# First stage of a hybrid recurrent/MoE layer: modulation product turned round, its units shared by two engines, another load order, projection begun among the units

## The chip, the cores and the metric

The kernel runs on one core of a Trainium2 chip. The time is the device time of one execution in microseconds; a measurement is the median of a few executions. The profiled execution has a time of its own beside the span of its trace.

## What is computed

The layer takes 1024 latent tokens `x` and 256 context tokens `ctx`, each of 1024 channels. This is the part that the change touches:

```
mod = silu(c) @ ada_w + ada_b                    # c: 1024, ada_w: 1024 x 6144; the same with c_ctx
sh1, sc1, ... = split(mod, 6)
h_lat = rmsnorm(x, norm1_g) * (1 + sc1) + sh1    # 1024 x 1024
h_ctx = rmsnorm(ctx, norm1_g) * (1 + csc1) + csh1
... = split(h_lat @ w_in), split(h_ctx @ w_in)   # w_in: 1024 x 2560
```

Behind it come a gated linear recurrence and a gated short convolution over the projections, an output projection, a router, a mixture of 32 experts (top 2 of the 8 experts in one of 4 groups), and a last norm. All of it is float32; the large products are made of three products of split operands (`hi*hi + hi*lo + lo*hi`).

## The kernel before, in words

Each engine has a program of its own and runs it in written order; semaphores (`wait_ge`, `then_inc`) tie the programs together. No scheduler moves anything.

The first stage makes `h_hi`/`h_lo` (1024 tokens) and `hc_hi`/`hc_lo` (256 context tokens), both with channels on the partitions, from `x_all`, in which tokens are on the partitions.

- **Loads.** SyncE loads the needed third of `ada_w` in eight pieces of 1 MB (`ada1`), then the first two pieces of `w_in` (`w`), into a ring of three buffers `piece`; a piece is loaded when the one three places ahead of it has been used (`mv_done` for a modulation piece). Between them stand the halves of `x` (2 MB each), the context (1 MB) and eight small tables of parameters (`prm`).
- **Norm.** ScalarE squares and sums rows (`squares`, L1139), VectorE makes the reciprocals (`roots`), and rows of `x_all` are scaled by VectorE (first half of `x`, L1486) and by ScalarE (`scale_rows`, L1131).
- **Modulation.** `modulation(q)` (L766) multiplies piece `q` by `silu_c` on TensorE: `silu_c` (2 columns) is the stationary operand and 256 columns of the weights stream by it, 8 products per piece. The result is two rows; VectorE copies them out (`mod_rows`, L1432), TensorE turns them into columns (`turn_mod`, L777), and VectorE makes scale `mod_a` and shift `mod_s` from them (`mod_cols`).
- **Units.** A unit is one block of 128 channels of one group of tokens (groups: tokens 0 to 511, 512 to 1023, context): 24 units. `turn(u)` (L790) transposes it on TensorE into a bank of PSUM, 4 blocks of 128x128 for a latent unit and 2 for a context unit; `unit_h` on VectorE (L1460) scales and shifts it into `h_tmp`, `unit` on ScalarE (L1151) rounds it into the `hi` part, and `unit_l` on VectorE (L1470) subtracts for the `lo` part.
- **Projection.** `main_tile(n)` makes 128 output channels for all tokens: for each of 8 blocks `j` of input channels two groups of three products of 512 columns (L752 to L754), 48 in all, and 24 of 256 columns for the context where it is needed. The weights are split by ScalarE (`split`, L1157) and GpSimd (`low`, L626). Tile 0 is entered when units 0 to 17 are turned, and turns the last six between its products.
- **Behind it.** Tile 1 follows tile 0 at once. VectorE computes eight small columns of coefficients from `lam` (L1510 to L1533), then a convolution over tile 0's result (`conv_first`, `conv_second`, L1547 and L1537), which the first gate product (L863, after tile 1) needs. SyncE loads the gate weights after GpSimd has zeroed their buffer, and the third `w` piece behind them.

## Time and profile before

| | |
|---|---|
| three runs | 1136.39, 1141.71, 1142.74 us, median 1141.71 us |
| profiled execution | 1136.4 us, span of its trace 1134.6 us |
| busy in the span | TensorE 94%, VectorE 81%, ScalarE 56%, GpSimd 22% |
| start of the first modulation product | 6.92 us |
| start of projection tile 0, of tile 1 | 64.15 us, 81.54 us |

All times of rows count from the start of the span. PE is a product on TensorE, PEld a load of its stationary operand (which overlaps products), SPq a transfer issued by SyncE. A float32 product with a plain operand has two records in the trace, each with a load of its own, so that a piece's 8 products of before are 16 records; a transposition, and each of the three products of a split pair, has one. PEclk is the granted clock of TensorE: 1.00 is 2.4 GHz, 0.50 is 1.2 GHz. The busy share says little of this stage, as an engine that waits inside a run of products can count as busy; starts of instructions say more.

### The profile page before, as it was taken

To read this page: it belongs to the slowest core of one execution; us is meant where nothing else is said; L and a number is where in the kernel's file an instruction comes from. 1 tells how busy PE (TensorE), PEld (TensorE's weight loads), DVE (VectorE), ACT (ScalarE), POOL (GpSimd) and SP (SyncE) were. 2 spreads that over 40 slices of the span, in tenths; PEclk is the share of its full clock that TensorE was granted. 3 is DMA by queue.
4 is the path that set the end of the run, shared out by engine and by line. 5 is a ranking of instruction groups with operands and counts; after the bars stand their busy time and mean duration, and the time that the engine had idled before them with its cause. 6 is when DMAs were issued, how large, how long until landed. Compare 5 with 4: busy or idle time off the path is not lost.

```text
span 1134.6 us, 13839 instructions
## 1 busy us (share of the span) xinstructions
PE 1064.6 (94%) x4874; PEld 842.5 (74%) x4874; DVE 916.4 (81%) x884; ACT 635.9 (56%) x571; POOL 255.0 (22%) x213
## 2 busy tenths in 40 slices
PE   6899898798999899989999999999999999999966
PEld 2466675476888688887888888888888888888842
DVE  2664867977979844677999999999999999999937
ACT  4545596682111321145767777676777767777714
POOL 0031123223312100012352313223231322313210
PEclk8999998899999999989999999999999999999988
DMA  9522111032473643259999999999999999999549
GB/s 336 185 61 75 38 38 62 14 111 75 149 240 133 248 150 119 93 196 371 423 419 374 388 387 374 379 386 379 375 389 389 378 383 379 387 387 383 204 165 393
DMA packets 73868, 295.38 MB, mean 260 GB/s; under 512 B 12678, under 2 KB 47590, under 8 KB 61543
## 3 DMA queue, kind: packets, MB, share of 16 engines
q1 hardware_dynamic: 64184, 277.58, 64.6%
q0 software_dynamic: 9504, 16.80, 3.9%
q8 instruction: 23, 0.38, 0.2%
q10 hardware_dynamic: 144, 0.52, 0.1%
q14 instruction: 13, 0.11, 0.0%
HBM read 283.33 MB, written 29.36 MB: 276 GB/s over the span
## 4 chain that ended last, share of the span: by engine, by line
PE 79%; DVE 7%; DMA 5%; ACT 5%; issue 3%; SPq 1%; POOL 1%; POOLq 0%; DVEq 0%; ACTq 0%
PE main L752 12%; PE main L753 12%; PE main L754 12%; PE lat L752 11%; PE lat L754 10%; PE lat L753 10%; PE main L1025 3%; PE lat L863 2%; PE b L1055 1%; DMA fin_y<-y_d 1%; PE b L908 1%; DMA x_all<-in_x 1%; DMA m_d<-m_row 1%; SPq L454 1%; DVE i_h L1589 1%
## 5 line engine op out<-in xcount | busy, mean ns | idle before, releaser
L1712 DVE TENSOR_TENSOR w_lo<-raw,w_hi 128x2048 fp32r<-128x2048 f32 x192 | 428.7, 2286 | 19.5 <-ACT w_hi L1293 19.5
L1293 ACT ACTIVATE w_hi<-raw 128x2048 fp32r<-128x2048 f32 x192 | 353.5, 1910 | 4.7 <-PE lat L754 4.5
L752 PE MATMUL lat<-w_hi,xT_hi 128*128 128x512 f32 x512 | 206.0, 402 | 2.6 <-DVE xT_lo L1949 2.6
L754 PE MATMUL lat<-w_hi,xT_lo 128*128 128x512 f32 x512 | 200.3, 391 | 0.0
L753 PE MATMUL lat<-w_lo,xT_hi 128*128 128x512 f32 x512 | 199.5, 390 | 0.0
L685 POOL DMA_INDIRECT y_d<-y_e,id_now x32 | 67.5, 2110 | 351.3 <-DVE y_e L1964 349.6
L752 PE MATMUL main<-h_hi,ws_hi 128*128 128x512 f32 x320 | 129.7, 405 | 4.5 <-POOL ws_lo L626 4.3
L753 PE MATMUL main<-h_lo,ws_hi 128*128 128x512 f32 x320 | 125.7, 393 | 0.0
L754 PE MATMUL main<-h_hi,ws_lo 128*128 128x512 f32 x320 | 125.6, 393 | 0.0
L752 PEld LDWEIGHTS lat<-w_hi,xT_hi 128*128 128x128 f32 x512 | 96.5, 188 | 29.2 <-DVE w_lo L1712 7.7
L754 PEld LDWEIGHTS lat<-w_hi,xT_lo 128*128 128x128 f32 x512 | 96.1, 188 | 21.0
L753 PEld LDWEIGHTS lat<-w_lo,xT_hi 128*128 128x128 f32 x512 | 96.3, 188 | 18.2
L626 POOL TENSOR_TENSOR ws_lo<-piece,ws_hi 128x1024 fp32r<-128x1024 f32 x20 | 52.8, 2642 | 235.3 <-ACT ws_hi L1157 235.3
L752 PE MATMUL main<-w_hi,hT_hi 128*128 128x512 f32 x256 | 102.7, 401 | 2.6 <-issue 2.6
L754 PE MATMUL main<-w_hi,hT_lo 128*128 128x512 f32 x256 | 100.9, 394 | 0.0
L753 PE MATMUL main<-w_lo,hT_hi 128*128 128x512 f32 x256 | 100.9, 394 | 0.0
L1328 ACT ACTIVATE xT_hi<-main 128x1024 fp32r<-128x1024 f32 x32 | 32.9, 1028 | 76.4 <-PE main L1025 76.4
L752 PEld LDWEIGHTS main<-h_hi,ws_hi 128*128 128x128 f32 x320 | 60.7, 190 | 17.6 <-POOL ws_lo L626 4.7
L754 PEld LDWEIGHTS main<-h_hi,ws_lo 128*128 128x128 f32 x320 | 60.8, 190 | 13.2
L753 PEld LDWEIGHTS main<-h_lo,ws_hi 128*128 128x128 f32 x320 | 60.9, 190 | 12.3
L1334 ACT ACTIVATE s_act<-lat 128x512 f32<-128x512 f32 x32 | 19.2, 599 | 88.7 <-PE lat L754 88.7
L752 PEld LDWEIGHTS main<-w_hi,hT_hi 128*128 128x128 f32 x256 | 48.6, 190 | 12.3 <-issue 2.8
(300 smaller groups left out, 1657.9 us busy)
## 6 DMA issues: line engine op xcount, KB each, us to landing
raw<-in_exp_w_gate SPq DMA_DIRECT2D x32, 2048.0 KB, 14.2
raw<-in_exp_w_up SPq DMA_DIRECT2D x32, 2048.0 KB, 16.2
raw<-in_exp_w_down SPq DMA_DIRECT2D x32, 2048.0 KB, 15.4
piece<-in_ada_w SPq DMA_DIRECT2D x24, 1024.0 KB, 5.3
piece<-in_w_in SPq DMA_DIRECT2D x10, 1024.0 KB, 5.8
fin_y<-y_d SPq DMA_DIRECT2D x8, 1024.0 KB, 12.0
x_all<-in_x SPq DMA_DIRECT2D x2, 2048.0 KB, 9.9
piece<-in_w_out SPq DMA_DIRECT2D x4, 1024.0 KB, 6.0
```

What stands on the lines that cost most here:

```text
L454: sp.dma_start(prm[at:at + n, :], src).then_inc(S["params_in"], 16)
L626: pool.tensor_tensor(ws_lo[n % 2][:], tile_weights(n), ws_hi[n % 2][:], ALU.subtract).then_inc(S["m_lo"], 1)
L685: pool.indirect_dma_start(out=y_d, out_offset=bass.IndirectOffsetOnAxis(ap=id_now[b.par][:].bitcast(U32), axis=0), in_=y_e[b.par][:], in_o ...
L752: pe.matmul(out_ap, a[0], b[0], start=first, stop=False)
L753: pe.matmul(out_ap, a[0], b[1], start=False, stop=False)
L754: return pe.matmul(out_ap, a[1], b[0], start=False, stop=last)
L863: mm = pe.matmul(lat[:, part, :], w, xc[:, LAT + 512 * part:LAT + 512 * part + 512], start=True, stop=True)
L1025: mm = pe.transpose(main[:, 0, P * j:P * j + P], x_e[b.par][:, j:D:KT], ident[:])
L1293: act.activation(w_hi[k][:], raw[c.slot][:, UNIT * hf:UNIT * hf + UNIT], ACT.Copy).then_inc(S["hi_done"], 1)
L1328: act.activation(xT_hi[:].rearrange("p j n -> p (j n)"), main[:, 0, :], ACT.Copy).then_inc(S["xh_set"], 1)
L1334: act.activation(s_act[:], lat[:, 0, :], ACT.Silu).then_inc(S["silu_e"], 1)
L1712: dve.tensor_tensor(w_lo[k][:], raw[c.slot][:, UNIT * hf:UNIT * hf + UNIT], w_hi[k][:], ALU.subtract)\
```

## The change

The operands of the modulation product change places: a 128x128 block of the weights is now stationary and the 2 columns of `silu_c` stream, 16 products per piece (2 blocks of output columns by 8 blocks `j`), 32 records. The result stands in columns at once, in `b6` or `b7`: `mod_rows`, `turn_mod` and the tile `mod_row` are gone. Units are ordered anew (context last) and use four buffers `h_tmp` and four banks (two of `lat`, two of `main[:, 1]`); the odd units' scale and shift is done by ScalarE (new `unit_h` there), the even ones' by VectorE. Four rows of the second group and the context are scaled by ScalarE and two by VectorE. The first half of `x` is loaded ahead of all pieces; the parameters are issued by ScalarE; the first `w` piece is loaded ahead of the last two modulation pieces. Modulation runs two pieces at a time, and tile 0 of the projection is entered after 12 units: its blocks `j` 0 to 3, then pieces 6 and 7 and four units, then `j` 4 to 7 and the context units. `low(0)` goes to VectorE; GpSimd zeroes the gate weights' buffer after the paddings and only when all units are done.

```diff
-        h_tmp = place("h_tmp", [P, 2, 512], F32, aT)
+        h_tmp = place("h_tmp", [P, 4, 512], F32, aT)
         squared = place("squared", [P, D], F32, aT + 8 * K)
-        mod_row = place("mod_row", [2, 2, PIECE], F32, aT + 12 * K)
...
-        kinds = [("ada1", i + w * N_ADA1 // 2) for i in range(N_ADA1 // 2) for w in range(2)]
+        ada1 = [("ada1", i + w * N_ADA1 // 2) for i in range(N_ADA1 // 2) for w in range(2)]
+        kinds = ada1[:N_ADA1 - 2] + [("w", 0)] + ada1[N_ADA1 - 2:]
...
-        units = [(g, 2 * k + i) for k in range(KT // 2) for g in range(3) for i in range(2)]
+        units = [(0, j) for j in range(4)] + [(1, j) for j in range(4)]
+        units += [(g, j) for k in (4, 6) for g in range(2) for j in (k, k + 1)] + [(2, j) for j in range(KT)]
+        N_LAT = 2 * KT
 
         def bank(u):
-            if u >= 18:
-
-                return main[:, 1, 512 * (u % 2):512 * (u % 2) + 512]
-            return main[:, (u % 4) // 2, 512 * (u % 2):512 * (u % 2) + 512]
+            return lat[:, u % 2, :] if u % 4 < 2 else main[:, 1, 512 * (u % 2):512 * (u % 2) + 512]
...
+            sp.dma_start(x_all[:, 0:4, :], x_rows[:, 0:4, :]).then_inc(S["x0_in"], 16)
             load_piece(0)
-            sp.dma_start(x_all[:, 0:4, :], x_rows[:, 0:4, :]).then_inc(S["x0_in"], 16)
             load_piece(1)
-            rows_in("conv_w", A["rnn_conv_w"][0].rearrange("k (c p) -> (k c) p", p=P))
-            rows_in("conv_b", A["rnn_conv_b"][0].rearrange("(c p) -> c p", p=P))
-            rows_in("ba", A["rg_ba"][0].rearrange("d (c p) -> (d c) p", p=P))
-            rows_in("bx", A["rg_bx"][0].rearrange("d (c p) -> (d c) p", p=P))
-            rows_in("lam", A["rg_lambda"][0].rearrange("d (c p) -> (d c) p", p=P))
-            rows_in("sc_w", A["sc_conv_w"][0].rearrange("k (c p) -> (k c) p", p=P))
-            rows_in("g1n", A["norm1_g"][0].rearrange("(c p) -> c p", p=P))
-            rows_in("ada_b", A["ada_b"][0, 0:2 * D].rearrange("(c p) -> c p", p=P))
             sp.dma_start(x_all[:, 4:8, :], x_rows[:, 4:8, :]).then_inc(S["x1_in"], 16)
             load_piece(2)
+            load_piece(3)
             sp.dma_start(x_all[:, 8:10, :], A["ctx"][0].rearrange("(t p) d -> p t d", p=P)).then_inc(S["xc_in"], 16)
-            for n in range(3, N_ADA1 + 2):
+            for n in range(4, N_ADA1 + 2):
...
             def modulation(q):
 
-                piece_wait(pe, q)
-                if q >= 2:
-                    pe.wait_ge(S["mrow_set"], q - 1)
-                for j in range(KT):
-                    mm = pe.matmul((b6, b7)[q % 2][0:2, 0:PIECE], silu_c[:, j:2 * KT:KT], piece[q % RING][:, j, :],
-                                   start=(j == 0), stop=(j == KT - 1))
-                mm.then_inc(S["mv_done"], 1)
-
-            def turn_mod(q):
-
-                pe.wait_ge(S["mrow_set"], q + 1)
-                if q >= 2:
-                    pe.wait_ge(S["mod_set"], q // 2)
+                pn = piece_no[ada1[q]]
+                piece_wait(pe, pn)
+                if q >= 4:
+                    pe.wait_ge(S["mod_set"], q // 2 - 1)
                 for h in range(2):
                     at = 2 * (2 * (q % 2) + h)
-                    mm = pe.transpose(lat[:, (q // 2) % 2, at:at + 2], mod_row[:, q % 2, P * h:P * h + P], ident[0:2, 0:2])
-                mm.then_inc(S["mrow_turned"], 1)
+                    for j in range(KT):
+                        mm = pe.matmul((b6, b7)[q // 2 % 2][:, at:at + 2], piece[pn % RING][:, j, P * h:P * h + P],
+                                       silu_c[:, j:2 * KT:KT], start=(j == 0), stop=(j == KT - 1))
+                mm.then_inc(S["mv_done"], 1)
 
             def turn(u):
 
                 g, j = units[u]
                 t0, nt, _ = groups[g]
 
-                pe.wait_ge(S["xs0_set" if g == 0 else "xs_set"], (4, 4, 6)[g])
+                pe.wait_ge(S["xs_set_v"], 4 if g == 0 else 6)
+                if g:
+                    pe.wait_ge(S["xs_set"], 2 if g == 1 else 4)
                 if u >= 4:
-
-                    pe.wait_ge(S["unit_h"], u - 1 if u >= 18 else u - 3)
+                    h_ready(pe, u - 4)
                 for t in range(nt):
                     mm = pe.transpose(bank(u)[:, P * t:P * t + P], x_all[:, t0 + t, P * j:P * j + P], ident[:])
                 mm.then_inc(S["turned"], 1)
 
             pe.wait_ge(S["silu_set"], 1)
-            modulation(0)
             pe.wait_ge(S["params_in"], 8 * 16)
             pe.transpose(lat[:, 1, 0:NROWS], prm[0:NROWS, :], ident[0:NROWS, 0:NROWS]).then_inc(S["params_turned"], 1)
+            pe.wait_ge(S["params_set"], 1)
+            modulation(0)
             modulation(1)
-            turn_mod(0)
-            turn_mod(1)
             turn(0)
             turn(1)
-            modulation(2)
             turn(2)
             turn(3)
+            modulation(2)
             modulation(3)
-            turn(4)
-            turn(5)
-            turn_mod(2)
-            turn_mod(3)
-            for k in range(1, KT // 2 - 1):
-                for u in range(6 * k, 6 * k + 3):
-                    turn(u)
-                modulation(2 * k + 2)
-                for u in range(6 * k + 3, 6 * k + 6):
-                    turn(u)
-                modulation(2 * k + 3)
-                turn_mod(2 * k + 2)
-                turn_mod(2 * k + 3)
+            for u in range(4, 8):
+                turn(u)
+            modulation(4)
+            modulation(5)
+            for u in range(8, 12):
+                turn(u)
 
             def main_tile(n, slot, uses, with_ctx):
 
                 pe.wait_ge(S["m_lo"], n + 1)
                 if uses is not None:
                     pe.wait_ge(free[slot], uses)
+                elif slot:
+                    h_ready(pe, len(units) - 2)
+                    h_ready(pe, len(units) - 1)
                 w = (ws_hi[slot], ws_lo[slot])
                 for j in range(KT):
                     if n == 0:
-                        if j >= KT - 2:
-                            pe.wait_ge(S["unit_lo"], len(units))
-                        else:
-
-                            turn(6 * 3 + j)
-                            pe.wait_ge(S["unit_lo"], 6 * (j // 2) + 6)
+                        if j == 4:
+                            modulation(6)
+                            modulation(7)
+                            for u in range(12, N_LAT):
+                                turn(u)
+                        if j == KT - 1:
+                            for u in range(N_LAT, N_LAT + 4):
+                                turn(u)
+                        pe.wait_ge(S["unit_lo"], max(i for i, (g, ju) in enumerate(units) if ju == j and g < 2) + 1)
                     for h in range(2):
...
+                    if n == 0:
+                        for u in range(N_LAT + 4, len(units)):
+                            turn(u)
                     for j in range(KT):
+                        if n == 0:
+                            pe.wait_ge(S["unit_lo"], N_LAT + j + 1)
...
+            def unit_h(u):
+                g, j = units[u]
+                t0, nt, s = groups[g]
+                act.wait_ge(S["turned"], u + 1)
+                act.wait_ge(S["mod_set"], j // 2 + 1)
+                if u >= 4:
+                    act.wait_ge(S["unit_lo"], u - 3)
+                act.activation(h_tmp[:, u % 4, 0:P * nt], bank(u)[:, 0:P * nt], ACT.Identity, scale=mod_a[:, s, j:j + 1],
+                               bias=mod_s[:, s, j:j + 1]).then_inc(S["unit_h_a"], 1)
+
+            def unit_pair(u):
+                unit_h(u + 1)
+                unit(u)
+                unit(u + 1)
...
-            unit(0)
-            unit(1)
-            scale_rows(1)
+            unit_pair(0)
+            scale_rows(1, 6)
+            for u in (2, 4, 6):
+                unit_pair(u)
+            split(0)
+            unit_pair(8)
+            unit_pair(10)
+            split(1)
             squares(2)
-            unit(2)
-            unit(3)
-            scale_rows(2)
-            for u in range(4, 18):
-                unit(u)
-            split(0)
-            for u in range(18, len(units)):
-                unit(u)
-            split(1)
+            unit_pair(12)
+            unit_pair(14)
+            scale_rows(2, 8)
+            for u in range(N_LAT, len(units), 2):
+                unit_pair(u)
...
-            mod_rows(0)
...
+            unit_h(0)
             roots(1)
-            mod_rows(2)
-            unit_run(2, 4)
+            dve.wait_ge(S["rstd_set"], 2)
+            scale_row(4)
+            scale_row(5)
+            unit_l(0)
+            mod_cols(1)
+            unit_h(2)
+            unit_l(1)
+            unit_l(2)
+            unit_h(4)
+            unit_l(3)
+            unit_l(4)
+            unit_h(6)
+            unit_l(5)
+            unit_l(6)
+            dve.wait_ge(S["m_hi"], 1)
+            dve.tensor_tensor(ws_lo[0][:], tile_weights(0), ws_hi[0][:], ALU.subtract).then_inc(S["m_lo"], 1)
+            mod_cols(2)
+            unit_h(8)
...
```

TensorE at the head of its program. Before (L766 is a modulation product, L796 the parameters' transposition, L777 `turn_mod`, L790 `turn`):

```order
L766 MATMUL b<-piece_96,silu_c 2x256 x8
L796 MATMUL lat<-ident,prm 128x80
L766 MATMUL b<-piece_97,silu_c 2x256 x8
L777 MATMUL lat<-ident,mod_row 128x2 x4
L790 MATMUL main<-ident,x_all 128x128 x8
L766 MATMUL b<-piece_98,silu_c 2x256 x8
L790 MATMUL main<-ident,x_all 128x128 x8
L766 MATMUL b<-piece_96,silu_c 2x256 x8
```

The same place now (L761 is the modulation product, L776 `turn`):

```order
L781 MATMUL lat<-ident,prm 128x80
L761 MATMUL b<-silu_c,piece_95 128x2 x16
L761 MATMUL b<-silu_c,piece_96 128x2 x16
L776 MATMUL lat<-ident,x_all 128x128 x8
L776 MATMUL main<-ident,x_all 128x128 x8
L761 MATMUL b<-silu_c,piece_97 128x2 x16
L761 MATMUL b<-silu_c,piece_95 128x2 x16
L776 MATMUL lat<-ident,x_all 128x128 x8
```

Where single pieces stood between eights of transpositions, two pieces (32 products, 64 records) now stand together, then 16 transpositions.

SyncE at the head of its program. Before:

```order
L472 DMA piece_96<-in_ada_w 128x8x256
L475 DMA x_all<-in_x 128x4x1024
L472 DMA piece_97<-in_ada_w 128x8x256
L454 DMA prm<-in_rnn_conv_w 16x128
```

The same place now:

```order
L473 DMA x_all<-in_x 128x4x1024
L471 DMA piece_95<-in_ada_w 128x8x256
L471 DMA piece_96<-in_ada_w 128x8x256
L476 DMA x_all<-in_x 128x4x1024
L471 DMA piece_97<-in_ada_w 128x8x256
```

The first half of `x` has passed the first piece, and the parameters have left this queue.

## Rows read from the trace of the kernel before

**Rows 1.** By stretch: length, busy PE, PEld, DVE, ACT, POOL (instructions), PEclk, DMA share, GB/s.
```profile
23.00:64.00 41.00, 33.26 (x176) 16.85 (x176) 28.44 (x57) 22.16 (x37) 2.34 (x1) 0.95 0.62 203
64.00:82.00 18.00, 17.84 (x93) 14.80 (x92) 12.33 (x26) 7.56 (x12) 5.90 (x10) 0.92 0.10 22
```

**Rows 2.** The chain of waits, its share by engine.
```profile
PE 79%; DVE 7%; DMA 5%; ACT 5%; issue 3%; SPq 1%; POOL 1%; POOLq 0%; DVEq 0%; ACTq 0%
```

**Rows 3.** Timeline of TensorE, three modulation pieces: start, length, instruction, count [idle before].
```profile
6.92 6.16 PE L766 MATMUL b<-piece,silu_c 128*2 128x256 f32 x16 [3.89 <-DMA piece<-in_ada_w]
...
24.92 3.62 PE L766 MATMUL b<-piece,silu_c 128*2 128x256 f32 x16
...
33.87 4.65 PE L766 MATMUL b<-piece,silu_c 128*2 128x256 f32 x16
```

**Rows 4.** Timeline of TensorE elsewhere: small products, each with a whole load.
```profile
403.20 1.96 PE L908 MATMUL b<-w_route,mT 128*128 128x40 f32 x16
...
502.40 3.62 PE L1012 MATMUL main<-blk_gate,slot_hot 128*128 128x32 f32 x16 [1.66 <-DVE blk_gate L1883]
```

**Rows 5.** The stretches around them, columns as in rows 1.
```profile
486.60:490.00 3.40, 3.40 (x26) 3.11 (x25) 2.05 (x8) 0.00 (x0) 0.00 (x0) 1.00 0.00 0
...
503.60:507.00 3.40, 3.40 (x17) 3.40 (x17) 3.15 (x2) 0.21 (x1) 1.64 (x1) 0.50 0.32 130
```

**Rows 6.** Timeline of TensorE, transpositions of the first stage.
```profile
39.87 1.53 PE L790 MATMUL main<-ident,x_all 128*128 128x128 f32 x12
...
63.38 1.11 PE L790 MATMUL main<-ident,x_all 128*128 128x128 f32 x4 [1.99 <-POOL ws_lo L626]
```

**Rows 7.** Timeline of TensorE, projection tile 0, its context part, tile 1, first gate.
```profile
65.58 0.63 PE L752 MATMUL main<-h_hi,ws_hi 128*128 128x512 f32 x1
66.00 0.63 PE L753 MATMUL main<-h_lo,ws_hi 128*128 128x512 f32 x1
...
67.70 0.39 PE L754 MATMUL main<-h_hi,ws_lo 128*128 128x512 f32 x1
67.93 0.40 PE L752 MATMUL main<-h_hi,ws_hi 128*128 128x512 f32 x1
...
78.67 0.28 PE L752 MATMUL b<-hc_hi,ws_hi 128*128 128x256 f32 x1
...
81.54 0.40 PE L752 MATMUL main<-h_hi,ws_hi 128*128 128x512 f32 x1
...
95.32 1.88 PE L863 MATMUL lat<-xc,gate_w 128*128 128x512 f32 x4
```

**Rows 8.** Timeline, the first instructions that waited for x and the parameters.
```profile
11.96 1.06 ACT L1139 ACTIVATE squared<-x_all 128x1024 f32<-128x1024 f32 x1 [8.46 <-DMA x_all<-in_x]
...
16.56 0.40 PE L796 MATMUL lat<-ident,prm 80*128 80x80 f32 x1 [3.48 <-DMA prm<-in_ada_b]
...
20.94 1.06 ACT L1139 ACTIVATE squared<-x_all 128x1024 f32<-128x1024 f32 x1 [2.68 <-DMA x_all<-in_x]
```

**Rows 9.** Timeline of VectorE, then of ScalarE: the steps of a unit.
```profile
23.22 0.41 DVE L1432 COPY mod_row<-b 2x256 f32<-2x256 f32 x1 [1.90 <-PE b L766]
...
24.66 1.53 DVE L1460 TENSOR_SCALAR h_tmp<-main,mod_a,mod_s 128x512 f32<-128x512 f32 x2 [0.23 <-PE main L790]
26.51 1.29 DVE L1470 TENSOR_TENSOR h_lo<-h_tmp,h_hi 128x512 fp32r<-128x512 f32 x2 [0.32 <-ACT h_hi L1151]
...
25.87 1.13 ACT L1151 ACTIVATE h_hi<-h_tmp 128x512 fp32r<-128x512 f32 x2
```

**Rows 10.** Timeline of VectorE and SyncE behind the units.
```profile
75.67 0.98 DVE L1510 TENSOR_SCALAR spt<-prmT 128x8 f32<-128x8 f32 x1
...
83.08 0.95 DVE L1547 TENSOR_SCALAR xc<-xr_pad,prmT 128x1283 f32<-128x1283 f32 x1 [1.18 <-ACT xr_pad L1237]
84.06 6.93 DVE L1537 SCALAR_TENSOR_TENSOR xc<-xr_pad,prmT,xc 128x1283 f32<-128x1283 f32 x3
...
84.08 0.39 SPq L472 DMA_DIRECT2D piece<-in_w_in x1
```

More of the change, by code:

```diff
@@ L631, in y_low @@
                 pool.tensor_tensor(y_lo[tile][:], src[:], y_hi[tile][:], ALU.subtract).then_inc(S["ylo_set"], 1)
-            low(0)
-            pool.wait_ge(S["turned"], len(units))
+            low(1)
             own.did(pool.memset(w_route[:], 0.0))
+            pool.wait_ge(S["c_set"], 1)
             own.did(pool.memset(b_route[:], 0.0))
-            own.wait()
-            pool.memset(gate_w[:], 0.0).then_inc(S["gatew_zero"], 1)
             pool.wait_ge(S["unit_lo"], len(units))
@@ L644, in _ @@
                 pool.memset(t[:, CTX:LAT], 0.0).then_inc(S["pads_set"], 1)
-            low(1)
+            own.wait()
+            pool.memset(gate_w[:], 0.0).then_inc(S["gatew_zero"], 1)
             for name, n in ACT_ORDER:
@@ L1457, in unit_h @@
                 dve.wait_ge(S["turned"], u + 1)
[L1458 to L1461 removed]
+                if u >= 4:
+                    dve.wait_ge(S["unit_lo"], u - 3)
+                dve.tensor_scalar(h_tmp[:, u % 4, 0:P * nt], bank(u)[:, 0:P * nt], mod_a[:, s, j:j + 1], mod_s[:, s, j:j + 1],
+                                  ALU.mult, ALU.add).then_inc(S["unit_h_v"], 1)
             def unit_l(u):
@@ L1469, in unit_l, with scale_row @@
                 dve.wait_ge(S["unit_hi"], u + 1)
-                dve.tensor_tensor(lo_, h_tmp[:, u % 2, 0:n], hi_, ALU.subtract).then_inc(S["unit_lo"], 1)
-            def unit_run(a, b):
-                for u in range(a, b):
-                    unit_h(u)
-                    if u > a:
-                        unit_l(u - 1)
-                unit_l(b - 1)
-            mod_rows(0)
+                dve.tensor_tensor(lo_, h_tmp[:, u % 4, 0:n], hi_, ALU.subtract).then_inc(S["unit_lo"], 1)
+            def scale_row(t):
+                dve.tensor_scalar(x_all[:, t, :], x_all[:, t, :], rstd[:, t:t + 1], None, ALU.mult).then_inc(S["xs_set_v"], 1)
             dve.wait_ge(S["params_turned"], 1)
@@ L1485, in _ @@
             for t in range(4):
-                dve.tensor_scalar(x_all[:, t, :], x_all[:, t, :], rstd[:, t:t + 1], None, ALU.mult).then_inc(S["xs0_set"], 1)
-            mod_rows(1)
+                scale_row(t)
             mod_cols(0)
-            unit_run(0, 2)
+            unit_h(0)
             roots(1)
-            mod_rows(2)
-            unit_run(2, 4)
-            roots(2)
-            mod_rows(3)
-            unit_run(4, 6)
-            mod_cols(1)
-            unit_run(6, 9)
-            mod_rows(4)
-            unit_run(9, 12)
-            mod_rows(5)
-            mod_cols(2)
-            unit_run(12, 15)
-            mod_rows(6)
-            unit_run(15, 18)
-            mod_rows(7)
-            mod_cols(3)
-            unit_run(18, 24)
+            dve.wait_ge(S["rstd_set"], 2)
[16 more added lines that the diff above has]
+            unit_h(8)
+            unit_l(7)
+            unit_l(8)
+            unit_h(10)
+            unit_l(9)
+            unit_l(10)
+            mod_cols(3)
+            unit_h(12)
+            unit_l(11)
+            unit_l(12)
+            unit_h(14)
+            unit_l(13)
+            unit_l(14)
+            roots(2)
+            unit_l(15)
+            for u in range(N_LAT, len(units), 2):
+                unit_h(u)
+                if u > N_LAT:
+                    unit_l(u - 1)
+                unit_l(u)
+            unit_l(len(units) - 1)
             lam = cols("lam")
```

48 lines of the change are left out of this document (26 added, 22 removed).

## The prediction

> **What bounds the kernel now.** I read the chain of waits first: TensorE holds 79% of it, and the other engines 7% or less [rows 2]. So the question is when TensorE gets from stage to stage, and above all when it starts projection tile 1: at 81.54 us [rows 7]. Everything behind that start runs on TensorE's own order, so a shift of it should be passed on to the end. Next the stretches: from 23 to 64 us the DMA engines are used to 62% and VectorE works 28.44 us of 41, from 64 to 82 us DMA has fallen to 10% [rows 1]. The stage is bound by no single engine; TensorE waits for pieces and scaled rows early and for units later.
>
> Then the timelines for prices. The reader should look at the granted clock in each, because the same instructions stand there at two speeds. A modulation piece takes 6.16 us at half clock and 3.62 us at full clock [rows 3]. The old form streams 256 columns and loads 2. The new one streams 2 and loads 128, which nothing in this stage does with a plain product.
>
> **Price of the new modulation product.** The nearest rows are the small products of 40 and 32 columns with a whole load. At full clock 16 take 1.96 us, less about 0.17 for the tail of the last: 0.112 us each. At half clock 16 take 3.62 us, less 0.12: 0.219 each [rows 4]. Doubling with the clock, at fewer streamed columns than loaded ones, says that the load sets the pace, so 2 columns should cost the same as 32. A piece has 32 such records: 32 x 0.112 = 3.6 us at full clock, 32 x 0.219 = 7.0 us at half. Against 3.62 and 6.16 nothing is gained on the products. From below: if only the streamed columns cost anything the product would be nearly free, but the rows with 32 and 40 columns exclude that.
>
> **Which clock.** This decides the case. The stretch 503.60 to 507.00 lies mostly in the run of 16 small products that began at 502.40 [rows 4]; PE and PEld were each busy 3.40 of 3.40 us, and the granted clock stayed at 0.50. In 486.60 to 490.00, with PEld busy less, 3.11 of 3.40, it was 1.00 [rows 5]. So being busy with loads does not keep or win the 2.4 GHz level. Before, each piece streamed 256 columns, stood alone, and the stage from 23 to 64 us had 0.95 of the clock [rows 1]. Now 64 records with 2 columns each stand together four times. I take 1.2 GHz for most of them.
>
> The Trainium skill (TensorE: Matmul & The Clock Gate, LDWEIGHTS (loading the stationary operand)) prices a load by its columns alone, 107 ns for 128, without a clock in the formula. The 3.62 us for 16 at half clock [rows 4] go against that; by the rule as written, an estimate, a piece would cost 3.4 us at either clock.
>
> **The sum, at half clock.** Other prices: a transposition 0.115 us at full clock (12 in 1.53, less the tail) and 0.212 at half (4 in 1.11) [rows 6]; a projection product of 512 columns 0.42 to 0.43 at half (65.58 to 66.00), 0.23 at full (67.70 to 67.93); 24 context products from 78.67 to 81.54, 0.12 each [rows 7].
>
> - First piece: it is now the third megabyte instead of the first. Before, the first piece and the first half of `x` (3 MB) had landed by 11.96 us [rows 8]. Start of modulation 12.0, against 6.92.
> - Pieces 0 to 5: 6 x 7.0 = 42.0, to 54.0.
> - Units 0 to 11: 48 transpositions x 0.212 = 10.2, to 64.2. The second piece of `x` landed at 20.94 [rows 8] and keeps its place behind 4 MB more, so no data are late.
> - Blocks `j` 0 to 3: 24 products, 8 at 0.43 before the clock rises (about what tile 0 needed before) and 16 at 0.23: 7.1, to 71.3.
> - Pieces 6 and 7: the clock was full; I take one at 3.6 and one at 7.0, to 81.9.
> - Units 12 to 15: 16 x 0.212 = 3.4, to 85.3.
> - `j` 4 to 6: 18 products, 8 at half, 10 at full: 5.7, to 91.0; `j` 7: 1.4; context units: 16 x 0.115 = 1.8; context products 2.9; tile 1 at 97.1.
>
> Each of the four blocks of 16 transpositions may itself lift the clock for what follows, as these are full-width work, and the piece at 33.87, behind 8 of them, took 4.65 us, so it began at half clock and ended at full [rows 3]. That would save 3.4 on the piece behind it twice and 1.6 on the products behind it twice: 10.0, tile 1 at 87.1. I take the middle, 92.1: 10.6 us later than 81.5.
>
> The Trainium skill (same page, Part 4: PE-mode transpose) says that a transposition does not count as busy for the clock. I take this as one of the cases: nothing is lifted, tile 1 at 97.1, 15.6 us later. The granted clock while few columns but many transpositions ran in the old stage (0.95) speaks against it.
>
> **What is removed or hidden.** The eight copies of 0.41 us [rows 9], the 16 small transpositions and the 3.48 us wait for parameters [rows 8] go; the parameters are issued by an engine that was idle until 11.96. All of that was either beside other work or replaced by waiting for the first piece. Sharing the units: a pair of 512 columns cost VectorE 1.53 + 1.29 = 2.8 us; now it costs it 0.77 + 1.29 = 2.1 us and ScalarE 1.13 plus one reading of PSUM, between 0.57 (what it takes for the same size from SBUF) and 0.77 (VectorE's price) [rows 9], so 1.9. Eight pairs are 17 us, spread over 60: worth nothing while TensorE is the later one, and worth something only at full clock. If that cover were gone the units would set 8 x 2.1.
>
> **What is uncovered.** Before, the last unit ended at 75.67 and tile 0 at 81.54; between them VectorE made the `lam` coefficients (75.67 to 81.9) and GpSimd zeroed buffers. Now the last context unit is needed by the last 3 context products, 0.4 us before the end. The convolution, at 1.5 us behind tile 0's end now (83.08), starts at about 5.9, and ends 8.0 later, at 13.9; the gate product stands at 95.32, 13.8 behind [rows 7, 10]. So 0 to 0.5 us. The third `w` piece was issued 2.5 us behind tile 0 (84.08) [rows 10]; now GpSimd's later zeroing puts it at about 10, and it lands 5 later, when ScalarE splits it about 15 behind: again 0 to 0.5, and queued behind that split are the sigmoids of the gates. I add 0.5 in all.
>
> Sum: 10.6 + 0.5 = 11 us. Against the profiled execution that is 1136.4 + 11 = 1147.4; the median of the runs is 5.3 above it, so 1141.7 + 11 = 1152.7, forecast 1152.
>
> **Rivals.**
> *Full clock through the modulation (13%).* Loads count after all, or the few columns do. Then 12.0, first piece at half 7.0 and seven at 3.6 = 32.2, 64 transpositions x 0.115 = 7.4, 48 products x 0.23 = 11.0, context 1.8 + 2.9, and some 2 us of waits for units: tile 1 at 69.3, 12.2 earlier, 1129 us. For it: half of the waits on TensorE before are gone. Against: rows 5. The two forms break even where about half of the way from 92.1 to 69.3 is made, that is when some four of the eight pieces run at full clock.
> *The load costs no more at half clock (7%).* Seven pieces 3.5 us cheaper than in my upper sum, 97.1 - 25 = 72: about 9 earlier, 1132 us, or less if only part holds. Against: rows 4.
> *It comes out even (8%).* Half clock, but the lifts fall well and pieces are ready: tile 1 at 84 to 87, 2 to 5 later, 1144 to 1147 us.
> *Half clock as summed (72%).* Tile 1 at 87 to 97.
>
> **How the numbers follow.** A few executions of this kernel differ by 6 us, so 0.5% (5.7 us) is about what can be told from no change. The likeliest case has a range of its own of 1146 to 1158. With a fifth left out, mostly the full-clock case, the range is 1138 to 1160, the upper end for no lift at all and 3 us of scatter. Slower: 0.69 of the main case and a little of the even one, 0.70. Same: 0.10. Faster: most of the two rivals, 0.20.
>
> **What would show it.** In the profile after: modulation products start near 12.0 (6.9 if the load order matters less than I think); a piece takes about 7.0 us at PEclk 0.50 (3.6 at 1.00 if I am wrong); mean clock from 12 to 64 us is 0.5 to 0.65; tile 0's first product at 57 to 64, tile 1's at 87 to 97 (69 in the rival). The gate product should stand 13.8 to 14.5 behind tile 1's start. What would make the forecast wrong is one thing above all: a granted clock near 1.00 in the paired modulation stretches.

## The result, and the profile after

The changed kernel takes 1151.14 us against 1139.48 us (medians of 20 executions each): a ratio of 1.0107, 95% interval 1.008 to 1.0133. It is 11.7 us slower; 11 had been summed. Its 20 executions lie between 1142.02 and 1158.93 us, those of the kernel before between 1132.45 and 1142.74 (but for one of 2718.75). Its profiled execution took 1153.74 us, with a span of 1152.0.

Three stretches of the profile after: length, busy PE, PEld, DVE, ACT, POOL (instructions), PEclk, DMA share, GB/s. The first two answer to [rows 1].

```profile
23.00:64.00 41.00, 41.00 (x203) 40.30 (x204) 15.55 (x30) 17.62 (x29) 0.00 (x0) 0.63 0.54 179
64.00:82.00 18.00, 18.00 (x98) 17.34 (x96) 1.90 (x6) 4.15 (x9) 2.79 (x3) 0.67 0.19 59
...
42.00:60.00 18.00, 18.00 (x87) 18.00 (x86) 8.21 (x14) 6.27 (x10) 0.00 (x0) 0.50 0.41 134
```

TensorE is now busy with products in every microsecond (its loads fill 40.30 of the 41 us), and its granted clock has gone from 0.95 to 0.63, in the middle of the stage to 0.50. VectorE has 12.9 us less to do from 23 to 64 us, partly removed, partly moved to ScalarE or to a later time, and the stage is no shorter for it. A busy share of 41.00 of 41.00 here marks the slower kernel: the column to read is the clock.

That column has a trap of its own. It reads 1.00 from the start of a trace up to the first change that was recorded in it, whatever the products do. In this trace that holds up to some 28 us, though the products before run at the pace of half clock, 0.215 us per record (below). With 0.50 put in for 23 to 28 us, 0.63 becomes 0.57 by estimate. So the clock has to be read together with the time of a known instruction.

The chain of waits after, by engine, against [rows 2]:

```profile
PE 82%; DVE 6%; DMA 4%; ACT 3%; issue 2%; SPq 1%; POOL 1%; POOLq 0%; DVEq 0%; ACTq 0%
```

Timeline of TensorE after: start, length, instruction, count [idle before]. It answers to [rows 3, 6, 7]; 64 records are a pair of pieces.

```profile
9.24 0.36 PE L781 MATMUL lat<-ident,prm 80*128 80x80 f32 x1 [6.20 <-DMA prm<-in_ada_b]
12.93 13.79 PE L761 MATMUL b<-silu_c,piece 128*128 128x2 f32 x64 [3.33 <-DMA piece<-in_ada_w]
26.58 1.95 PE L776 MATMUL lat<-ident,x_all 128*128 128x128 f32 x8
28.32 1.50 PE L776 MATMUL main<-ident,x_all 128*128 128x128 f32 x8
29.66 10.90 PE L761 MATMUL b<-silu_c,piece 128*128 128x2 f32 x64
...
43.87 13.65 PE L761 MATMUL b<-silu_c,piece 128*128 128x2 f32 x64
...
60.69 0.78 PE L744 MATMUL main<-h_hi,ws_hi 128*128 128x512 f32 x1
...
67.54 11.19 PE L761 MATMUL b<-silu_c,piece 128*128 128x2 f32 x64
...
94.08 0.40 PE L744 MATMUL main<-h_hi,ws_hi 128*128 128x512 f32 x1
...
107.86 1.88 PE L852 MATMUL lat<-xc,gate_w 128*128 128x512 f32 x4
109.58 0.59 PE L854 MATMUL b<-xc,gate_w 128*128 128x256 f32 x2
113.80 2.97 PE L852 MATMUL lat<-xc,gate_w 128*128 128x512 f32 x4 [3.63 <-ACT i_h L1209]
...
119.69 0.58 PE L744 MATMUL main<-h_hi,ws_hi 128*128 128x512 f32 x1
```

A pair of pieces at half clock takes 13.79 us, 0.215 us per record. The pair at 29.66 began at full clock and ended at half, in 10.90 us, and so did the one at 67.54. Tile 0 begins 3.5 us earlier than before (60.69 against 64.15), but with two pieces and four units still to come inside it. Tile 1 begins 12.54 us later, the first gate product 12.54 later (107.86 against 95.32), tile 2 13.90 later (119.69 against 105.79). At the start of tile 19 the shift is 13.79 still. So what the stage costs is settled at tile 1, and 1.4 us come between the first gate and tile 2. The profiled pair differs by 17.4 us in span, more than the medians do: some 3.6 us of it arise after tile 19, 2.1 of them up to the start of the gate tables, where part of the work runs at half clock in both kernels, but longer in this execution; it is not told further here.

### The profile page after: what moved, and what is told of

It reads as the page before. It is cut to its first block, busy times and chain, and to the rows that moved or that the text cites. A ratio compares the mean times of both kernels' runs of the same rounds, so it can differ in the third digit from the quotient of the medians.

```text
span 1152.0 us, 14046 instructions
## 1 busy us (share of the span) xinstructions
PE 1087.6 (94%) x4986; PEld 889.6 (77%) x4986; DVE 905.3 (79%) x867; ACT 640.6 (56%) x581; POOL 255.3 (22%) x212
## 4 chain that ended last, share of the span: by engine, by line
PE 82%; DVE 6%; DMA 4%; ACT 3%; issue 2%; SPq 1%; POOL 1%; POOLq 0%; DVEq 0%; ACTq 0%
PE main L744 12%; PE main L745 12%; PE main L746 12%; PE lat L744 11%; PE lat L746 10%; PE lat L745 10%; PE b L761 4%; PE main L1014 3%; PE lat L852 2%; DMA piece<-in_ada_w 2%; PE b L1044 1%; DMA fin_y<-y_d 1%; PE b L897 1%; PE lat L776 1%; DVE i_h L1615 1%
```

## Experiments

The theories when the runs were chosen: **C** (clock) says that 2 streamed columns behind each load of 128 leave TensorE at 1.2 GHz, and that this is the whole loss; **P** (price) says that the turned product is dear by itself, at any clock; **O** (order) says that the new order (`x` first, units in pairs, tile 0 split) delays the chain. All starts below are of the profiled execution of the kernel named, one for each. A ratio is to executions of the kernel before that were taken beside it (their medians: 1139.48 us beside after, 1139.85 to 1141.47 in the other groups); it is not the quotient of the two medians. Every ratio is within 2% of 1, so what tells the kernels apart is whether the intervals stay clear of 1 and of each other.

| kernel | median us | ratio | tile 0 | tile 1 | tile 2 |
|---|---|---|---|---|---|
| before | | | 64.15 | 81.54 | 105.79 |
| after | 1151.14 | 1.0107 [1.008, 1.0133] | 60.69 | 94.08 | 119.69 |
| 128 columns | 1128.51 | 0.9911 [0.988, 0.9943] | 42.72 | 69.98 | 96.57 |
| 32 columns | 1148.35 | 1.0084 [1.0052, 1.0116] | 57.42 | 87.78 | 111.19 |
| piece 0 before `x` | 1151.07 | 1.0099 [1.0072, 1.0127] | 55.06 | 88.41 | 113.96 |
| old operand roles | 1133.05 | 0.9948 [0.9928, 0.9967] | 44.71 | 72.91 | 99.54 |
| single pieces | 1154.86 | 1.0128 [1.0094, 1.0163] | 63.29 | 93.57 | 120.02 |
| 128 columns, third piece early | 1126.42 | 0.9886 [0.9861, 0.9912] | 42.59 | 69.85 | 94.11 |
| 64 columns, third piece early | 1131.87 | 0.9942 [0.9921, 0.9964] | 48.88 | 76.13 | 98.69 |
| 128 columns, late tile 0 | 1128.49 | 0.9904 [0.9872, 0.9937] | 52.39 | 68.96 | 94.44 |
| 128, third early, piece 0 first | 1124.91 | 0.9857 [0.9837, 0.9877] | 42.34 | 69.61 | 93.84 |
| 128, third early, units unshared | 1127.43 | 0.9884 [0.9863, 0.9905] | 42.68 | 71.36 | 93.92 |
| the same, tile 0 late, parameters later | 1124.84 | 0.9863 [0.9844, 0.9882] | 53.61 | 70.17 | 92.73 |

### The clock alone: 128 streamed columns

The same products with the same loads in the same order; the 2 columns of `silu_c` are repeated by a broadcast view, 64 times, so that each product streams 128 columns and the first two of its result are used.

```diff
-                    at = 2 * (2 * (q % 2) + h)
+                    at = 128 * (2 * (q % 2) + h)
...
-                        mm = pe.matmul((b6, b7)[q // 2 % 2][:, at:at + 2], piece[pn % RING][:, j, P * h:P * h + P],
-                                       silu_c[:, j:2 * KT:KT], start=(j == 0), stop=(j == KT - 1))
+                        mm = pe.matmul((b6, b7)[q // 2 % 2][:, at:at + 128].rearrange("p (r s) -> p r s", s=2), piece[pn % RING][:, j, P * h:P * h + P],
+                                       silu_c[:, j:2 * KT:KT].unsqueeze(1).to_broadcast([P, 64, 2]), start=(j == 0), stop=(j == KT - 1))
```

> The changed kernel with one edit: each modulation product streams silu_c 64 times over (128 columns instead of 2), into 128 columns of its PSUM bank, of which two are read. Loads, products and order are the same. If the clock is what costs (my theory), the granted clock in the modulation stretches goes to 1.00 behind the first piece, a pair of pieces takes about 7.4 us instead of 13.8, and tile 1 starts at 12.9 + 7.0 + 7 x 3.7 + 7.4 + 11.0 + 5.7 + 2 = about 72 instead of 94.1: some 20 us faster than the changed kernel, ratio to the kernel before 0.988 to 0.993. If it is the whole load of the weights as such that costs (rival), the pieces stay at 6.9 us, and with more columns they can only get longer: ratio 1.01 or more.

Timeline of its TensorE, and the stretch from 42 to 60 us:

```profile
12.88 9.30 PE L761 MATMUL b<-silu_c,piece 128*128 128x128 f32 x64 [3.40 <-DMA piece<-in_ada_w]
...
23.91 7.42 PE L761 MATMUL b<-silu_c,piece 128*128 128x128 f32 x64
```
```profile
42.00:60.00 18.00, 18.00 (x125) 16.28 (x123) 8.27 (x18) 10.40 (x18) 2.75 (x3) 1.00 0.37 120
```

64 times the arithmetic per product, and the pair takes 7.42 us instead of 10.9 to 13.8. The clock stands at 1.00 where it stood at 0.50. Tile 1 comes 24.1 us earlier than after, the median falls by 22.6 us, and the kernel is 0.9% faster than before. P is out: a record of the turned product costs 0.115 us at 2.4 GHz. C holds, and with it the loss is more than explained. The four executions of this kernel lie within 3.3 us of each other, where after has 16.9 us between its 20.

### How much streaming: 32 and 64 columns

The same edit with `to_broadcast([P, 16, 2])`, and with `[P, 32, 2]` (that one also with the early third piece, below).

> As the wide one, with 32 columns streamed instead of 128. If activity of the clock follows the streamed columns, 32 behind a load of 128 are like the small products that stood at half clock in the kernel before: pieces stay at 6.9 us each, tile 1 near 94, ratio 1.007 to 1.014. If any work beside the load were enough, this one would be as fast as the wide one.

> As the one with 128 columns and the third piece first, but 64 columns streamed. A product then costs the load alone, 0.108 instead of 0.115 us, 8 x 32 x 0.007 = 1.8 us less, if the clock stays at full. If half the columns are too few to bring or keep it there, pieces of 5 to 7 us come back: 5 to 15 us slower than with 128, ratio 0.993 to 1.003. I expect in between: the first pair at half clock throughout, 13.8, and the later ones at full or mixed.

Timeline with 32 columns, then with 64:

```profile
12.76 13.84 PE L761 MATMUL b<-silu_c,piece 128*128 128x32 f32 x64 [3.44 <-DMA piece<-in_ada_w]
...
29.85 10.60 PE L761 MATMUL b<-silu_c,piece 128*128 128x32 f32 x64
...
43.71 10.60 PE L761 MATMUL b<-silu_c,piece 128*128 128x32 f32 x64
```
```profile
12.85 13.88 PE L761 MATMUL b<-silu_c,piece 128*128 128x64 f32 x64 [3.47 <-DMA piece<-in_ada_w]
...
29.94 7.81 PE L761 MATMUL b<-silu_c,piece 128*128 128x64 f32 x64
...
40.12 7.26 PE L761 MATMUL b<-silu_c,piece 128*128 128x64 f32 x64
```

Two stretches of the 32-column kernel, inside the pair at 29.85:

```profile
29.90:33.30 3.40, 3.40 (x32) 3.40 (x31) 0.66 (x2) 2.38 (x3) 0.00 (x0) 1.00 0.50 165
...
36.90:40.30 3.40, 3.40 (x18) 3.40 (x18) 0.00 (x0) 0.00 (x0) 0.00 (x0) 0.50 0.36 122
```

With 32 columns the clock rose behind the first three of the four blocks of 16 transpositions (here 32 products in 3.40 us) and was lost again inside the pair (18 in 3.40). So tile 1 came at 87.78, where near 94 had been expected, though the ratio fell into the range expected. With 64 the first pair did not win the clock (13.88), but once the transpositions had, the pairs kept it. Between 64 and 128 columns the first pair and the 16 transpositions behind it make the difference, 6.3 us at tile 1 (76.13 against 69.85) and 5.4 us in the medians.

### The operand roles undone in the new order

The old product (2 columns stationary, 256 streamed), its copies and its small transpositions, put into the new order of loads, units and tile 0.

```diff
+                for j in range(KT):
+                    mm = pe.matmul((b6, b7)[q % 2][0:2, 0:PIECE], silu_c[:, j:2 * KT:KT], piece[pn % RING][:, j, :],
+                                   start=(j == 0), stop=(j == KT - 1))
...
+                if q % 2:
+                    turn_mod(q - 1)
+                    turn_mod(q)
```

> The changed kernel with the modulation products of before (silu_c stationary, 256 columns streamed, rows copied out by VectorE and turned by TensorE) in the new order, everything else as changed. Clock theory: first piece 6.2 us at half clock, then 3.6 each at full, plus some 1.3 us per pair for copies and turning: 12.9 + 6.2 + 7 x 3.6 + 4 x 1.3 + 7.4 + 11.0 + 5.7 + 2 = 76 for tile 1, ratio 0.992 to 0.997. Rival: it is the new order of loads, units and tile 0 that costs: tile 1 stays near 90, ratio 1.006 or more.

```profile
24.20 7.07 PE L760 MATMUL b<-piece,silu_c 128*2 128x256 f32 x32
31.78 0.41 PE L774 MATMUL b<-ident,mod_row 2*128 2x2 f32 x4 [0.51 <-DVE mod_row L1462]
```

The pair takes 7.07 us, and the transpositions of `x` start 7.92 us behind its beginning (32.12), where with 128 columns they start 7.26 behind it: between lies the turning of the rows. Tile 1 stands at 72.91 (76 had been expected), 8.6 earlier than before: this is what the rest of the change (loads, order, shared units) is worth with the old product, and O is out as a cause of loss. It gives a ratio of 0.9948, 6.4 us in the medians. From it to the 128-column kernel there are 2.9 us at tile 1 and 4.5 in the medians: this is what the turned product is worth when its clock is kept. The intervals of the two ratios overlap; of the four executions of the 128-column kernel three are faster than all eight of this one. So the change consists of +8.6, +2.9 and -24.1 us at tile 1, which is the -12.5 measured.

No run splits the 8.6 us. The waits of TensorE from 7 us to tile 1, before and then in this kernel from 12 us on (in all, times, longest), show what is gone:

```profile
PE main L790 <- ACT x_all L1131: 4.1, 2, 3.7
PE lat L796 <- DMA prm<-in_ada_b: 3.5, 1, 3.5
PE main L790 <- POOL ws_lo L626: 2.0, 1, 2.0
PE lat L777 <- DVE mod_row L1432: 1.6, 3, 1.0
```
```profile
PE b L774 <- DVE mod_row L1462: 2.5, 4, 0.9
PE main L745 <- DVE h_lo L1502: 0.6, 1, 0.6
```

The waits for rows of `x` scaled by ScalarE, for the parameters and for GpSimd's part of the weights are gone, 9.6 us in all, against a start of the modulation that is 5.8 us later. That these are what the rest of the change gained is argued from the traces, not shown by a run.

### Load order, and pieces one at a time

Piece 0 is issued before the first half of `x`:

```diff
-            sp.dma_start(x_all[:, 0:4, :], x_rows[:, 0:4, :]).then_inc(S["x0_in"], 16)
             load_piece(0)
+            sp.dma_start(x_all[:, 0:4, :], x_rows[:, 0:4, :]).then_inc(S["x0_in"], 16)
```

> The changed kernel with the first modulation piece loaded ahead of the first half of x again. As TensorE was the later one from its first piece on, the first product should start near 7.5 instead of 12.9 and tile 1 at 88 to 90 instead of 94.1: about 5 us faster than the changed kernel, ratio 1.003 to 1.008. Rival: the rows of x are then late, or the second piece, and nothing is gained: ratio 1.01.

```profile
9.70 0.36 PE L781 MATMUL lat<-ident,prm 80*128 80x80 f32 x1 [6.63 <-DMA prm<-in_ada_b]
10.39 13.81 PE L761 MATMUL b<-silu_c,piece 128*128 128x2 f32 x64 [0.33 <-DVE prmT L1487]
```

The start came at 10.39, not at 7.5: the transposition of the parameters stands ahead of `modulation(0)` in TensorE's program, and they land at 9.7, behind the first megabytes. Of the 2.5 us won, nothing shows in the median (1151.07 against 1151.14), although the profiled execution has tile 1 at 88.41. That one, at 1144.80 us, lost less of its clock (0.62 from 42 to 60 us, where after has 0.50): two of its blocks of 16 transpositions raised it, with the second 8 in 1.60 and 1.50 us, where after has one such block. The ten executions of this kernel lie between 1142.35 and 1155.61, so 2.5 us can't be told in either direction. A ratio of 1.003 to 1.008 had been expected; 1.0099 was measured, which is the number of the rival. The rival's reason, rows of `x` or a second piece that come too late, is not in the trace: the first pair runs through and the transpositions follow it at once, at 24.07.

Pieces 2 to 5 one by one, each with 8 transpositions behind it, still with 2 columns:

> The changed kernel (2 columns streamed) with pieces 2 to 5 no longer in pairs: piece 2 stands between units 1 and 2, piece 3 between units 3 and 4, piece 4 between 5 and 6, piece 5 between 7 and 8. Clock theory: 2 columns leave the clock at half however they are placed, so tile 1 stays within 3 us of 94, ratio 1.008 to 1.014. Rival (it is the pairing): single pieces between transpositions keep the clock up as before the change, tile 1 comes 8 to 15 us earlier, ratio 0.997 to 1.003.

```diff
             turn(1)
+            modulation(2)
             turn(2)
             turn(3)
-            modulation(2)
             modulation(3)
-            for u in range(4, 8):
-                turn(u)
+            turn(4)
+            turn(5)
             modulation(4)
+            turn(6)
+            turn(7)
             modulation(5)
```
```profile
26.28 1.95 PE L776 MATMUL lat<-ident,x_all 128*128 128x128 f32 x8
28.02 6.83 PE L761 MATMUL b<-silu_c,piece 128*128 128x2 f32 x32
```
```profile
28.00:34.70 6.70, 6.70 (x34) 6.70 (x33) 2.39 (x5) 3.89 (x5) 0.00 (x0) 1.00 0.55 180
```

All four single pieces took 6.83 us and the four blocks of 8 transpositions before them 1.95: half clock throughout by these times, where a block of 8 takes 1.03 in the 128-column kernel. The clock column of the stretch around the first single piece says 1.00 all the same, as no change had been recorded yet in this trace. Pairing is not the fault; the product is.

### The third piece of `w_in`

SyncE issues it ahead of the gate weights, on the 128-column kernel:

```diff
-            for n in range(4, N_ADA1 + 2):
+            for n in range(4, N_ADA1 + 3):
...
-            for n in range(N_ADA1 + 2, piece_no[("w", 4)]):
+            for n in range(N_ADA1 + 3, piece_no[("w", 4)]):
```

> The kernel with 128 streamed columns, and the third piece of w_in issued ahead of the gate weights instead of behind them. The wait of ScalarE for that piece (0.95 us there, 1.24 in the changed kernel) goes; the first gate to tile 2 takes 10.5 to 11.5 us instead of 12.8, all behind it comes about 1 to 2 us earlier: ratio 0.987 to 0.991 to the kernel before. Rival: the wait is covered and the time stays at 0.991.

The timelines that tell it, of ScalarE and SyncE after, then of ScalarE and TensorE in this kernel:

```profile
110.60 1.06 ACT L1174 ACTIVATE ws_hi<-piece 128x1024 fp32r<-128x1024 f32 x1 [1.24 <-DMA piece<-in_w_in]
...
104.70 0.39 SPq L471 DMA_DIRECT2D piece<-in_w_in  x1
```
```profile
85.02 1.06 ACT L1174 ACTIVATE ws_hi<-piece 128x1024 fp32r<-128x1024 f32 x1
...
88.22 3.44 PE L852 MATMUL lat<-xc,gate_w 128*128 128x512 f32 x4 [2.27 <-ACT i_h L1209]
```

After, ScalarE waited 1.24 us for that piece with the gates' sigmoids queued behind it, and TensorE waited 3.63 us for those. With the early issue the split waits for nothing and TensorE 2.27 us. Tile 2 comes 2.5 us earlier (94.11 against 96.57), with tile 1 within 0.13. Of the 2.5 us, 1.1 are this wait (3.34 us in the 128-column kernel without the early piece); nearly all of the rest is clock: the first four gate products behind the wait took 3.44 us here and 3.75 there, and the ones behind them 1.89 and 2.67. The medians agree in size (2.1 us), but the two intervals overlap.

### Early tile 0, shared units, and the best version

Tile 0 entered only after all latent units, on the 128-column kernel (`modulation(6)`, `modulation(7)` and units 12 to 15 moved from `j == 4` to ahead of `main_tile`):

> The kernel with 128 streamed columns, with the early entry of tile 0 undone: pieces 6 and 7 and units 12 to 15 come ahead of its first block. TensorE has the same work; it loses what the units behind piece 7 take on ScalarE and VectorE, less what it now needs not wait: tile 1 1 to 4 us later than 70.0, ratio 0.992 to 0.995. If the early entry is where the gain of the new order comes from, it is 8 later, ratio 0.998.

1128.49 against 1128.51 us; tile 1 is 1.0 us earlier, where 1 to 4 us later had been expected, although tile 0 begins 9.7 us later. Entering it amid the units reorders work of one engine that is hardly ever short of work, and gains nothing at full clock; at half clock it was not tried.

All units scaled and shifted by VectorE alone, on the kernel with the early third piece:

> 128 streamed columns, third piece first, but VectorE scales and shifts all units itself again (in the new order, with four buffers). A pair of latent units then takes VectorE about 2.9 us instead of 2.1. The units behind a block of four transposed ones end some 1.5 us later, and TensorE waits for them in blocks 4 to 7 and in the context part: tile 1 2 to 4 us later than 69.9, ratio 0.990 to 0.993. If the sharing is hidden, it stays at 69.9 and 0.9886.

Waits of TensorE in it: in all, times, longest.

```profile
PE main L744 <- DVE h_lo L1480: 1.5, 1, 1.5
```

Its gate products behind the wait for the sigmoids:

```profile
89.72 1.96 PE L852 MATMUL lat<-xc,gate_w 128*128 128x512 f32 x4 [2.27 <-ACT i_h L1208]
```

Tile 1 is 1.5 us later (71.36 against 69.85; 2 to 4 had been expected), so at full clock the sharing is not wholly hidden. At tile 2 nothing of it is left (93.92 against 94.11), but not because a wait takes it up: TensorE waits 2.27 us for the sigmoids in both, and here the four products behind that wait ran at full clock, 1.96 us, where they took 3.44 with shared units. Why the clock held here is open. 1127.43 against 1126.42 us can't be told apart.

Then together: 128 columns, the third piece early, piece 0 before `x`; and once more with a late tile 0 and the parameters' transposition between pieces 0 and 1.

> 128 streamed columns, third piece first, and the first modulation piece loaded ahead of the first half of x. The first product starts at 10.4 instead of 12.6 (the parameters come ahead of it, as in the run with the load order alone), but the first rows of x are scaled about 2 us later, at 21, when the first pair is done at 19.8: tile 1 at 69 to 70 against 69.9, nothing gained, ratio 0.987 to 0.991. If loading x first is worth something it is in this form: tile 1 1 us or more later.

> 128 streamed columns, third piece first, late entry of tile 0, first piece ahead of x, and the parameters' transposition between pieces 0 and 1. First product at 7, tile 1 at 67.5 to 69, ratio 0.984 to 0.989: the fastest of all by 0 to 2 us. The loads (piece 2 lands at about 24) hold it there.

Timeline of TensorE, of the first, then of the second:

```profile
22.01 1.09 PE L776 MATMUL lat<-ident,x_all 128*128 128x128 f32 x8 [2.51 <-DVE x_all L1484]
```
```profile
7.55 5.90 PE L761 MATMUL b<-silu_c,piece 128*128 128x128 f32 x32 [4.54 <-DMA piece<-in_ada_w]
...
15.64 3.84 PE L761 MATMUL b<-silu_c,piece 128*128 128x128 f32 x32 [2.12 <-DMA piece<-in_ada_w]
22.16 1.94 PE L776 MATMUL lat<-ident,x_all 128*128 128x128 f32 x8 [2.68 <-DVE x_all L1483]
```

The first product starts at 7.55, and the first transposition stands at 22.16 all the same: it waits for scaled rows of `x`. The early start has become idle time, 2.12 and 2.68 us, and the second wait costs the clock for the next block (1.94 instead of 1.03). 1124.91 and 1124.84 us are the lowest medians and the same: 1.4% faster than before, 2.3% faster than after. Their intervals overlap with that of the kernel with 128 columns and the early third piece (1126.42), so that what they add to it is not shown. For the second of them tile 1 had been expected at 67.5 to 69; it stands at 70.17.

## Why the prediction was right, and where its steps were off

**Which clock: held, and decided the case.** Half clock in the paired modulation was read off [rows 5] and is there: 0.50 from 42 to 60 us. For the mean from 12 to 64 us, 0.5 to 0.65 had been named, and the column gives 0.70; with 0.50 for the time up to 28 us, when the column stands at 1.00 and the products at half pace, it is 0.55 by estimate. What [rows 5] showed was one stretch in which such products did not win the clock. That they do not keep it either is shown by the pairs at 29.66 and 67.54, which began at full clock and ended at half. The 128-column run shows that this is the cause, by 24.1 us at tile 1.

**Price of the product: held.** 7.0 us per piece had been worked out from 3.62 us for 16 [rows 4]; 13.79 for two were measured. At full clock 3.6 had been worked out; 7.42 for two. The Trainium skill (TensorE: Matmul & The Clock Gate, LDWEIGHTS (loading the stationary operand)) prices a load by its columns, 107 ns for 128, which makes an estimate of 6.8 us for 64. The 7.42 us at 2.4 GHz are near that, the 13.79 us at 1.2 GHz are twice as much and go against it.

**Start of modulation: 12.0, measured 12.93.** The working gave the load order 5 us (12.0 against 6.92). Its size was wrong, as it looked at the first product alone: the parameters hold it at 10.3 to 10.4 if the piece is early, and with these out of the way the rows of `x` hold the first transposition at 22.0 to 22.2. At full clock the price of `x` first is about nothing (tile 1 at 69.61 and 69.85).

**Lifts by transpositions: mis-sized.** 10.0 us from lifts at every block had been set against none, and the middle, 5.0, taken; 2.9 came. In the trace after, the block at 26.58 did raise the clock (1.95 for its first 8, 1.50 for its second 8, and the pair behind took 10.90), the three later ones did not (13.65 behind the second, and the projection products behind the others began at half clock). In the execution with piece 0 first, two of four did. The middle gave tile 1 at 92.1, measured were 94.08. The wide scatter of the changed kernel, and the narrow one of the kernel with 128 columns, fit a number of lifts that differs from one execution to the next; only one execution of each kernel has a trace, so this is not shown. The Trainium skill (same page, Part 4: PE-mode transpose) says that a transposition does not count as busy for the clock; the rise at 28.32, with nothing but 2-column products and transpositions before it, disagrees; the other three blocks, and those of 8 in the single-piece run, agree. What sets it apart stays open.

**Context part.** 24 products were summed at 2.9 us. They began at 90.20 and ended at 94.08, 3.88 us. They ran at full clock, but the last of them waited for the context units' parts, a little each time:

```profile
92.68 0.39 PE L744 MATMUL b<-hc_hi,ws_hi 128*128 128x256 f32 x1 [0.17 <-DVE hc_lo L1481]
```

**What is uncovered: 0.5 us, measured 1.4.** The convolution was sized rightly: the gate product stands 13.78 us behind tile 1, as before. The third piece was named too, its issue put at about 10 us behind the end of tile 0 and its landing 5 later. It was issued 10.6 behind (104.70) and split at 110.60, but the wait was 1.24 us, not 0 to 0.5. The sigmoids behind it on ScalarE passed it on: from the first gate product to tile 2 it takes 11.83 us, before 10.47, and TensorE's wait for the sigmoids has grown by as much, from 2.27 to 3.63 us. Issued early, on the 128-column kernel, the piece gives a wait of 2.27 us again: the third piece is what lengthened it. The whole distance also depends on the clock behind the wait. It was 10.47 us with the early piece (83.64 to 94.11) and 12.80 without (83.77 to 96.57), but 8.78 in the run with unshared units.

**What is removed or hidden: held at half clock.** In the changed kernel VectorE's 12.9 us bought nothing: TensorE waited 0.2 us for VectorE between the first pair and tile 1. At full clock parts of it are worth something, as had been said of the sharing: 1.5 us at tile 1 for that, and 2.9 for a product that needs no copies and no turning of rows, which had been taken to be beside other work. That the early tile 0 is worth nothing had not been costed by itself; the late-tile-0 run shows it at full clock.

**The full-clock rival.** It had put tile 1 at 69.3 and the kernel at 1129 us; with the clock given back by 128 columns these are 69.98 and 1128.51. The working of the case that did not happen is what the best experiment was built on.

Sum: 10.6 + 0.5 = 11 stands against 12.54 + 1.4 = 13.9 at tile 2 in the trace and 11.7 in the medians. That it comes so near to 11.7 is in part luck. At tile 1 the lifts (2.1 us fewer than taken), the later start (0.9) and the context part (1.0) add up to 4.0 us too little, and 2.0 us of that came back because the first six pieces, the transpositions and the projection blocks had each been priced a little high; and the two profiled executions lie 5.7 us further apart than the medians. The mechanism, half clock by narrow streaming, is not luck: it was named, and the runs show it.

## What to carry to other kernels

Before operands change places so that fewer columns stream, look at the granted clock in stretches where the kernel already runs such products: a fully busy TensorE at 0.50 is slower than one with gaps at 1.00, and the busy share hides it. Check the clock column against the time of a known instruction, above all near the start of a trace. If the turned product is wanted, let it stream repeated columns through a broadcast view (128 here), which cost 0.2 us per pair against 64 columns and kept the 2.4 GHz. An earlier start of a stage is worth what the next late thing allows, so follow the second and third wait before counting the first.

## What the hardware showed that was not expected

- 64 records that load 128 columns each took 7.42 us with 128 streamed columns, and 7.25 with 64, at full clock, where 32 records that load 2 columns and stream 256 took 7.07; at half clock 13.79 with 2, 13.84 with 32, 13.88 with 64. So up to as many columns as are loaded the streaming cost 0.2 us at most, of 7 to 14.
- More work made the engine faster: 2 to 128 streamed columns, everything else equal, 1151.14 to 1128.51 us.
- With 64 columns per load the first pair, after 3.47 us of idle time, stayed at half clock for all of its 13.88 us, and the pairs behind transpositions took 7.81 to 7.25: the same products did not win the clock and did keep it.
- The clock rose behind three of the four blocks of 16 transpositions with 32 streamed columns around them, and with 2 behind one of four in one execution and two of four in another (piece 0 first).
- Behind the same wait of 2.27 us for the sigmoids, the same four gate products took 1.96 us in one kernel and 3.44 in another, which differ in the clock after the wait.
- The clock column said 1.00 for 28.00 to 34.70 us of the single-piece run, while 32 records took 6.83 us.
